# Scores, linear outputs and chunk sums by pairs on row halves, forget sums broadcast from DRAM, and norm sums added on GpSimd

## What was changed

It has six parts.

- Forget scores are made for two heads at a time. Head 2j lies in rows 0 to 63 and head 2j+1 in rows 64 to 127 of one tile, and the two matmuls of each piece, one per row half and each to a bank of its own, stand next to each other. The copy of queries and keys (`spread`) is one operation instead of two, and the zeroing of the other halves goes.
- The forget sums of the keys go to a tensor in DRAM and are read back to all 128 partitions; GpSimd adds the mask to them for each head (`fox_base`), and VectorE adds that tile instead of the mask.
- Linear outputs (`gla_o`) are made for two heads, and chunk sums (`gla_u`) for two chunks at a time, again with neighbouring matmuls on different row halves and in different banks.
- The decay sums of the delta rule are spread once (`dg_gb`) and no longer a second time by chunks (`dg_gc`); VectorE reads them from the first bank, in two more operations by row halves for each of the two tiles, and a bank less is held.
- At the two layer norms GpSimd adds six of the eight tiles, where each tile had a matmul; at three of the RMS norms it adds all eight, where it added six. The number of sum matmuls goes from 8 to 3 and from 3 to 1.
- The durations that the planner assumes are changed for these stages, so that the fixed order is another.

```diff
-PRE = 6
+PRE = {"ln1": 6, "rms": 6, ("down", 0): 6, ("down", 1): 8, ("down", 2): 6, ("out", 0): 8, ("out", 1): 8}
...
-        if square and n < PRE:
+        if n < PRE[site]:
             if n:
                 yield from need(*[("pre_sum", site, j) for j in order[site][1:n]])
                 yield from do("pre_sum", site, k)
-            if n < PRE - 1:
+            if n < PRE[site] - 1:
...
-        yield from grab(("dg_gc", g))
         yield from do("dg_gb", g)
-        r = yield from do("dg_decays", g)
-        give(("dg_gc", g), "dg_decays", 4 * r - 1)
+        yield from do("dg_decays", g)
...
-        yield from grab(("dg_u", g), 3)
+        yield from grab(("dg_u", g), 2)
...
-        o.lands(("fox_c_there", l), 0.2)
+        go(forget_spread(l))
         yield from grab(("forget", l))
         yield from do("forget_turn", l)
         yield from do("forget_cols", l)
         give(("forget", l), "forget_v", 6 * (l + 1))
+
+    def forget_spread(l):
+        yield o.now + 2.2
+        put("fox_spread", l)
+        o.lands(("fox_c_there", l), 5.0)
...
-        for c in range(5):
-            yield from grab(("gla_u", l, c))
-            yield from do("gla_u", l, c)
-            go(gla_state(l, c))
+        for i, pair in enumerate(((0,), (1, 2), (3, 4))):
+            yield from grab(("gla_u", l, pair[0]), len(pair) - 1)
+            if i:
+                yield from grab(("gla_u", l, pair[1]))
+            yield from do("gla_u", l, i)
+            for c in pair:
+                go(gla_state(l, c))
         yield from need(("gla_state", l, 4), ("scaled", l, "gq", 0), ("scaled", l, "gq", 1))
-        for h in range(GLA_HEADS):
-            yield from grab(("gla_o", l, h), 2)
-            yield from do("gla_o", l, h)
-            go(norm_out(l, h, ("gla_o", l, h)))
+        for i in range(GLA_HEADS // 2):
+            yield from grab(("gla_o", l, 2 * i), 2)
+            yield from grab(("gla_o", l, 2 * i + 1), 1)
+            yield from do("gla_o", l, i)
+            for h in (2 * i, 2 * i + 1):
+                go(norm_out(l, h, ("gla_o", l, h)))
...
+    def fox_base(l, h):
+        yield from need(("fox_c_there", l))
+        if h >= NFOX:
+            yield from need(("fox_out", l, (h - NFOX) // 2))
+        yield from do("fox_base", l, h)
+
     def fox_pair(l, j):
+        for h in (2 * j, 2 * j + 1):
+            go(fox_base(l, h))
+        yield from need(("spread", l, "fq", j), ("spread", l, "fk", j))
+        if j:
+            yield from need(("fox_base", l, 2 * j))
+        yield from grab(("fox", l, 2 * j), 3)
+        yield from grab(("fox", l, 2 * j + 1), 2)
+        yield from do("fox_scores", l, j)
         for h in (2 * j, 2 * j + 1):
             go(fox_head(l, h))
...
-        j = h // 2
-        yield from need(("spread", l, "fq", j), ("spread", l, "fk", j), ("fox_c_there", l))
-        if h >= NFOX:
-            yield from need(("fox_out", l, (h - NFOX) // 2))
-        yield from grab(("fox", l, h), 2)
-        yield from do("fox_scores", l, h)
-        yield from need(("forget_cols", l))
+        yield from need(("forget_cols", l), ("fox_base", l, h))
...
+        def tile_summed(site, k):
+            if site == "ln1":
+                return "mix", at("mix", k)
+            if site == ("down", 0):
+                return "down", at("down", 0, NG - 1, k)
+            return "sum_square", at("sum_square", site, k)
...
-        fqx, fkx = part(G0, 8, LEN2), part(G0 + 2176, 8, LEN2)
-        by_parity = lambda x: x.rearrange("p (j r) t -> p r j t", r=2)
-        EXTRA = (64, 0)
+        fq, fk, fsum = part(G0, 4, LEN2), part(G0 + 1088, 4, LEN2), part(G0 + 2176, 8, LEN2)
...
                 sp.wait_ge("forget_v", 6 * l + 4)
-                sp.wait_ge("fox_zero", 6)
                 if l:
-                    sp.wait_ge("fox_scores", FOX_HEADS * l)
-                for r, row in enumerate(EXTRA):
-                    e.dma_start(by_parity(fkx)[row:row + 1, r, :, :], thin[4 * r:4 * r + 4, 4, :]).then_inc(S["fox_c"], 16)
+                    sp.wait_ge("fox_base", 3 * FOX_HEADS * l)
+                e.dma_start(forget_out[:, :], thin[0:8, 4, :]).then_inc(S["fox_c"], 16)
+
+            def fox_spread(l):
+                sp.wait_ge("fox_c", 32 * l + 16)
+                e.dma_start(fsum, forget_out.rearrange("h t -> (h t)").rearrange("(o n) -> o n", o=1).broadcast_to([P, FOX_HEADS * LEN2])).then_inc(S["fox_c"], 16)
...
-                b, c = enter("dg_gb", g), enter("dg_gc", g)
-                rows = g_rows.rearrange("p (a r j) -> p r a j", a=2, r=2)
+                b = enter("dg_gb", g)
                 pe.wait_ge("rows_v", 6)
                 for hh in range(2):
-                    mm(b[:, hh * SEQ:(hh + 1) * SEQ], C("ident", 1, rows=8, at=2 * g + hh).broadcast_to([8, P]), g_rows)
-                for hh in range(2):
-                    for r in range(2):
-                        t = mm(c[half(r), hh * P:(hh + 1) * P], C("ident", 1, rows=8, at=2 * g + hh).broadcast_to([8, CH]), rows[:, r])
+                    t = mm(b[:, hh * SEQ:(hh + 1) * SEQ], C("ident", 1, rows=8, at=2 * g + hh).broadcast_to([8, P]), g_rows)
...
-                if site == "ln1":
-                    pe.wait_ge("mix", k + 1)
-                    src = Xs[:, k, :]
-                elif site == ("down", 0):
-                    pe.wait_ge("down", at("down", 0, NG - 1, k))
+                T = SEQ if site in ("ln1", ("down", 0)) else LEN2
+                if k == o.order[site][0]:
+                    pe.wait_ge("pre_sum", at("pre_sum", site, o.order[site][PRE[site] - 1]))
+                    src = sq[:, k, 0:T]
+                elif T == SEQ:
+                    pe.wait_ge(*tile_summed(site, k))
                     src = Xs[:, k, :]
                 else:
-                    pe.wait_ge("sum_square", at("sum_square", site, k))
-                    if k == o.order[site][0]:
-                        pe.wait_ge("pre_sum", at("pre_sum", site, o.order[site][PRE - 1]))
+                    pe.wait_ge(*tile_summed(site, k))
                     src = sq[:, k, :]
-                T = src.shape[1]
                 summed = o.sums[site]
                 mm(b[:, 0:T], C("ones"), src, k == summed[0], k == summed[-1]).then_inc(S["x_sum"], 1)
 
...
-            def gla_u(l, c):
-                j = 0 if c == 0 else 1 + (c - 1) // 2
-                r0 = 0 if c == 0 else CH * ((c - 1) % 2)
-                n = META if c == 0 else CH
-                b = enter("gla_u", l, c)
+
+            def gla_u(l, i):
+                chunks = (0,) if i == 0 else (2 * i - 1, 2 * i)
+                n = META if i == 0 else CH
+                b = [enter("gla_u", l, c) for c in chunks]
                 pe.wait_ge("gla_k_kept", 4 * (l + 1))
                 pe.wait_ge("tokens_kept", 2 * max(at("tokens_keep", l, "gv", m) for m in range(4)))
                 for h in range(GLA_HEADS):
-                    i, o0 = h // 2, 64 * (h % 2)
-                    t = mm(b[o0:o0 + 64, i * P:(i + 1) * P], gkt[r0:r0 + n, j, h * 64:(h + 1) * 64], gvt[r0:r0 + n, j, h * P:(h + 1) * P])
+                    for r in range(len(chunks)):
+                        rows = slice(CH * r, CH * r + n)
+                        t = mm(b[r][half(h), (h // 2) * P:(h // 2 + 1) * P], gkt[rows, i, h * 64:(h + 1) * 64], gvt[rows, i, h * P:(h + 1) * P])
                 t.then_inc(S["gla_u"], 1)
 
-            def gla_o(l, h):
-                i, o0 = h // 2, 64 * (h % 2)
-                b = enter("gla_o", l, h)
+
+            def gla_o(l, i):
+                b = [enter("gla_o", l, 2 * i + r) for r in range(2)]
                 pe.wait_ge("gla_state", 2 * at("gla_state", l, 4))
                 pe.wait_ge("scaled", scaled_rank(l, "gq", i))
                 for c in range(5):
                     a, n = (0, META) if c == 0 else (META + (c - 1) * CH, CH)
-                    t = mm(b[:, a:a + n], hist[o0:o0 + 64, 2 * c + i, :], gq[o0:o0 + 64, i, a:a + n])
+                    for r in range(2):
+                        t = mm(b[r][:, a:a + n], hist[half(r), 2 * c + i, :], gq[half(r), i, a:a + n])
...
-            def fox_scores(l, h):
-                b = enter("fox", l, h)
-                pe.wait_ge("scaled", max(at("spread", l, "fq", h // 2), at("spread", l, "fk", h // 2)))
-                pe.wait_ge("fox_zero", 6)
-                pe.wait_ge("fox_c", 16 * 2 * (l + 1))
+
+            def fox_scores(l, j):
+                b = [enter("fox", l, 2 * j + r) for r in range(2)]
+                pe.wait_ge("scaled", max(at("spread", l, "fq", j), at("spread", l, "fk", j)))
                 for at_, (a, w), n, tile, mask_at in PIECES:
-                    t = mm(b[0:w, at_:at_ + n], fqx[:, h, a:a + w], fkx[:, h, 0:n])
+                    for r in range(2):
+                        t = mm(b[r][0:w, at_:at_ + n], fq[half(r), j, a:a + w], fk[half(r), j, 0:n])
...
-                dst = fqx if name == "fq" else fkx
+                dst = fq if name == "fq" else fk
```

(95 more changed lines are left out.)

## The computation

```python
def gla_chunk_causal(q, k, v, log_a):          # 16 meta tokens are chunk 0, then four chunks of 64
    ...
    u_r, decay_r = chunk_kv_summary(k_r, v_r, a_r)   # the chunk sums: u[c] = sum_s diag(b_end / b_s) k_s v_s^T
    def step(s, inp):
        u_c, d_c = inp
        s = d_c[..., None] * s + u_c
        return s, s
    ...
    o_r = jnp.einsum('bhntk,bhnkv->bhntv', q_r, states)  # the linear outputs

def forgetting_attention(q, k, v, log_f):      # softmax(q k^T / sqrt(d) + c_t - c_s) v over s <= t
    c = jnp.cumsum(log_f.astype(jnp.float32), axis=1)
    ...
        logits = (jnp.einsum('bqhd,bkhd->bhqk', q_b, kf)
                  + c_b[..., None] - c_k[:, :, None, :])
        logits = jnp.where(key_pos[None, :] <= q_pos[:, None], logits, -jnp.inf)
    ...

def chunk_gated_delta_rule(q, k, v, g, beta):
    g = jnp.cumsum(g, axis=-1)                 # decay sums within a chunk of 64
    diff = g[..., :, None] - g[..., None, :]
    decay = jnp.where(causal, jnp.exp(jnp.where(causal, diff, 0.0)), 0.0)
    ...

def rms_norm(x, g):
    y = xf * lax.rsqrt(jnp.mean(xf * xf, axis=-1, keepdims=True) + EPS)
```

## Where the time went without the edit

| | before |
|---|---|
| median of 3 executions | 1366.9 us |
| lowest and highest | 1365.16 and 1366.92 us |
| the profiled execution's own time | 1366.58 us |
| its span | 1364.8 us |
| TensorE busy | 1312.9 us (96%) |
| VectorE busy | 924.4 us (68%) |
| ScalarE busy | 782.1 us (57%) |
| GpSimd busy | 502.0 us (37%) |
| mean share of the DMA queue of the loads | 50.6% |

### Its profile

One profiled execution on the slowest core, in us unless ns is written; L12 is line 12 of the kernel. 1 busy time (PEld: TensorE's weight loads), 2 busy tenths in 40 slices (PEclk: granted clock), 3 DMA queues, 4 the chain that ended last, 5 costly groups with the idle time before them and its releaser, 6 DMA issues.

```text
span 1364.8 us, 27661 instructions
## 1 busy us (share of the span) xinstructions
PE 1312.9 (96%) x11272; PEld 1255.5 (92%) x11272; DVE 924.4 (68%) x1536; ACT 782.1 (57%) x1460; POOL 502.0 (37%) x521
## 2 busy tenths in 40 slices
PE   6898999999999799999899999999999999999997
PEld 6898888888999799999887989999999898999997
DVE  6886685866466797767784458667578445876765
ACT  2554655644564565645667567546468656764643
POOL 0699999892032241302125031304042403140403
PEclk9899999999999999999989999999999999999999
DMA  9766544452555256665413345555554243566551
GB/s 384 260 225 225 188 160 133 152 159 79 170 185 175 89 171 212 187 180 155 148 51 105 125 137 164 178 172 181 153 177 146 85 132 102 178 191 187 182 164 58
DMA packets 63502, 221.92 MB, mean 163 GB/s; under 512 B 7904, under 2 KB 10000, under 8 KB 62352
## 3 DMA queue, kind: packets, MB, share of 16 engines
q1 hardware_dynamic: 63376, 220.15, 50.6%
HBM read 219.06 MB, written 1.05 MB: 161 GB/s over the span
## 4 chain that ended last, share of the span: by engine, by line
PE 84%; POOL 7%; DVE 5%; ACT 1%; DMA 1%; SPq 1%; issue 1%; DVEq 0%; POOLq 0%; ACTq 0%
PE bank L1443 81%; POOL w_ada_late L2774 3%; PE bank L1446 2%; POOL arena L2776 2%; DVE weights_lo L2222 2%; DVE arena L2230 1%; SPq L1391 1%; POOL arena L2811 1%; DMA arena<-in_w_early 1%; DMA w_ada_late<-in_w_late 0%; ACT arena L1806 0%; DVE residual L2230 0%; POOL arena L2772 0%; DVE residual L2222 0%; DVE small L2686 0%
## 5 line engine op out<-in xcount | busy, mean ns | idle before, releaser
L2222 DVE TENSOR_TENSOR weights_lo<-raw_weights,weights_hi 128x1024 fp32r<-128x1024 f32 (+1 forms) x367 | 456.8, 1248 | 233.6 <-ACT weights_hi L1812 233.2
L1812 ACT CAST weights_hi<-raw_weights 128x1024 fp32r<-128x1024 f32 (+1 forms) x367 | 378.5, 1033 | 373.4 <-PE bank L1443 363.9
L1443 PE MATMUL bank<-hin_hi,weights_hi 128*128 128x256 f32 (+2 forms) x1576 | 469.0, 298 | 9.7 <-POOL hin_lo L2741 4.4
L1443 PE MATMUL bank<-hin_hi,weights_lo 128*128 128x256 f32 (+2 forms) x1576 | 452.6, 287 | 0.0
L1443 PE MATMUL bank<-hin_lo,weights_hi 128*128 128x256 f32 (+2 forms) x1576 | 451.5, 286 | 0.0
L1443 PE MATMUL bank<-u_hi,weights_hi 128*128 128x256 f32 (+3 forms) x1312 | 379.6, 289 | 9.5 <-POOL u_lo L2741 6.4
L1443 PE MATMUL bank<-u_lo,weights_hi 128*128 128x256 f32 (+3 forms) x1312 | 373.2, 284 | 0.0
L1443 PE MATMUL bank<-u_hi,weights_lo 128*128 128x256 f32 (+3 forms) x1312 | 373.1, 284 | 0.0
L1443 PEld LDWEIGHTS bank<-hin_hi,weights_hi 128*128 128x128 f32 x1576 | 302.8, 192 | 20.1 <-issue 10.7
L1443 PEld LDWEIGHTS bank<-hin_lo,weights_hi 128*128 128x128 f32 x1576 | 302.9, 192 | 1.2 <-issue 0.5
L1443 PEld LDWEIGHTS bank<-hin_hi,weights_lo 128*128 128x128 f32 x1576 | 302.6, 192 | 0.0
(11 more groups left out here) (148 smaller groups left out, 1077.7 us busy)
## 6 DMA issues: line engine op xcount, KB each, us to landing
raw_weights<-in_weights SPq DMA_DIRECT2D x343, 512.0 KB, 3.7
w_ada_late<-in_w_late SPq DMA_DIRECT2D x32, 512.0 KB, 3.8
raw_weights<-in_weights SPq DMA_DIRECT2D x24, 384.0 KB, 3.0
arena<-in_w_early SPq DMA_DIRECT2D x8, 1024.0 KB, 11.6
arena<-in_bias SPq DMA_DIRECT2D x8, 256.0 KB, 3.6
residual<-in_x SPq DMA_DIRECT2D x1, 1024.0 KB, 13.9
out_x<-residual SPq DMA_DIRECT2D x8, 128.0 KB, 2.0
constants<-in_consts SPq DMA_DIRECT2D x1, 952.0 KB, 15.5
```

Of the source, the lines that this page charges most:

```text
L1443: return e.matmul(dst, left, right, start=start, stop=stop, skip_group_check=skip)
L1812: e.copy(unit_hi(i), unit_raw(i)).then_inc(S["split_hi"], 1)
L2222: return e.tensor_tensor(dst, a, b, op)
```

## Measured

The kernel now needs 1.1% less time.

The kernel after takes 1350.22 us (median of 4 executions, 1349.27 to 1351.18), the kernel before 1366.61 us (median of 4). The ratio is 0.9885, with a 95% interval from 0.9873 to 0.9897: 16.4 us faster. The forecast was 1346 us, between 1338 and 1356.

A forecast was written before the change was run, and what follows sets the result against it. TensorE, busy in 1312.9 of 1364.8 us, was taken to bound the kernel wherever the change acts. Five savings sum to 22.9 us, with 2 us given back, for a forecast of 1346 us, between 1338 and 1356.

The forecast's parts named there:

- chunk sums: Linear attention's chunk sums on TensorE: eight chunks of 0.65 us pair up, saving 2.3 us.
- linear outputs: Linear outputs on TensorE: eight heads of 1.25 us; small matmuls pair less well, saving 4 of 10 us.
- That TensorE bounds the parts: Wherever the change acts, TensorE is the limit, so its saved time comes off the span unless a new wait appears.
- forget scores: Forget attention's scores on TensorE: sixteen heads take 15.8 us; pairing on row halves saves 7.5 us.
- second decay rows: The second set of decay rows on TensorE goes, saving 2.0 of its 2.6 us.
- norm sums: Sum matmuls at the norms: ten of 256 columns and six of 272 go from TensorE, saving 7.1 us.
- what is given back: Norm tiles about 1 us late at three norms and a shifted fixed order: 2 us; GpSimd and DVE have idle time.
- The strongest way to a slower time: Row-half pairs do not overlap; DRAM trip and GpSimd additions hold banks, TensorE waits 15 us per layer: 1375 us; slower 0.03.

## Looking back

### Why the prediction was right, and where it was off

**What made the kernel faster.** The change takes 23.6 us of busy time from the engine that bounds the kernel: TensorE went from 1312.9 to 1289.3 us. The largest part, about 11 us, is the overlap of neighbouring matmuls on different row halves and in different banks. The scores of two heads take 1.05 us and took 1.98; with the same instructions in another order, so that the two row halves no longer alternate, they take 2.08 us. The linear outputs of two heads take 1.26 us and in the other order 1.97. That is 1.03 us in each of 8 pairs and 0.71 in each of 4. With that order for scores and linear outputs, in a kernel without GpSimd's mask additions, the time rose from 1346.3 to 1365.0 us, and by 12 us between executions at like granted clock (one execution of the slower kernel at 0.985 against two at 0.985 and 0.986). This is the main cause of the outcome, and it is shown. Whether the row halves or the banks make the overlap was not separated.

**A gain for another reason.** The prediction had the chunk sums save time by pairs on row halves. They saved 2.4 us, but they do so in either order: one chunk's 8 records took 0.59 us, two chunks' 16 records take 0.59 us alternating and 0.61 us when the row halves do not alternate. A group of such small matmuls has a cost that hardly depends on how many there are, and joining two groups saves one such cost. The linear outputs hold some of this too: two heads apart took 2.51 us, joined but not alternating 1.97, alternating 1.26. So about 4.4 us of the gain come from joining groups, which the prediction did not name.

**That TensorE bounds the parts.** The prediction took TensorE's time one to one off the span, with 2 us given back. Of the 23.6 us of busy time 15.4 came off the span. It had read TensorE as busy for 58 to 60 of every 60 us where the change acts; the stretch from 640 to 700 us, where the second block's attention starts, had 52.6 of 60 and a mean granted clock of 0.89, and was left out.

**The terms of the sum.** The prediction said 22.9 us in all:

| part | forecast, us | measured, us | how |
|---|---|---|---|
| forget scores | 7.5 | 7.4 | 16 heads of 0.99, now 8 pairs of 1.05 |
| linear outputs | 4.0 | 5.0 | 8 heads of 1.25, now 4 pairs of 1.26 |
| chunk sums | 2.3 | 2.4 | 8 of 0.59, now 4 pairs of 0.59 |
| second decay rows | 2.0 | up to 2.6 | the group is gone; no run puts it back |
| norm sums | 7.1 | 5.7 | busy time with the old sums put back |
| together | 22.9 | 23.1 | TensorE's busy time fell by 23.6 |

For the scores the prediction halves 15.8 us and writes 7.5 where half is 7.9. The estimate that small matmuls pair less well was too careful: the linear outputs halve, for the two reasons above. The norm sums were counted too high by 1.4 us. The errors nearly cancel, and that is luck.

The Trainium skill, "TensorEngine Tiling (Array Packing)", Key Properties, says that different tiles of the array can load weights and multiply in parallel. The trace agrees: 12 records cover 1.05 us when the row halves alternate and 2.08 us when they do not.

**The step that failed: what is given back.** The prediction allowed 2 us for delays and the shifted order. It is 8.2 us of new idle time (51.9 to 60.1 us), which is why the time is 1350.2 and not 1346. The largest part, 3.0 us, lies at the start of the first layer with its forget attention (676 to 760 us), where TensorE's waits went from 5.8 to 8.8 us; in the forget attention itself they went from 0.9 to 4.7.

- 2.5 us there hang on the forget sums and the mask additions on GpSimd. The additions of five heads take 8.79 us and hold back the scaling that the transposes wait for. With the read left out and the additions cut to one column TensorE was busy for 39.97 of the 40 us in which it was busy for 37.47, and the kernel took 1346.3 us.
- The prediction asked only whether GpSimd had idle time on average (24 us of 60 busy). It had; but the additions stand on a chain, forget sums to DRAM and back, additions, maximum, exponential, scaling, transposes, and they delay it.
- TensorE's waits for the low parts of the output units' inputs, made on GpSimd, grew by 3.1 us (6.4 to 9.5). They stay at 9.6 us without the read and the additions and fall to 7.8 with the old norm sums. What makes the rest of them is open.
- With the old sums put back TensorE was busy 5.7 us more and idle 4.1 us less, and the kernel took 1352.6 us. Moving sums to GpSimd thus gained about 2 us, not 7. At the second layer's output units and norm (1120 to 1170 us) TensorE's waits are 2.5 us before, 4.2 after, and 3.3 with the old sums. The fixed order differs in that run as well, so not all of the 4.1 us need be the sums'.
- The rest is short waits that were not taken apart. Those for GpSimd's late sums in the first block, 7.5 us against 6.4, are no evidence for a cost of the change: in kernels whose first block is that of the kernel after they are between 5.4 and 7.9 us.

**The strongest way to a slower time** was that row halves would not overlap and the trip would hold banks, 1375 us. That figure still has the 22.9 us of gain in it, with 30 us of waits; without the overlap it would be higher. The first half is refuted above. The second half is smaller and different: the trip itself costs nothing more here. With the read of the forget sums left out and GpSimd's additions kept, the kernel was slower (1356.9 us). GpSimd then made its additions beside VectorE's scans, one of which took 4.07 us instead of 0.71, and the mean granted clock was lower. With the additions held until the scans were done it took 1350.0 us, as with the trip. One of its four executions took 1356.8 us at a low clock and without a slow scan, so how much of the difference is the collision is not shown.

**The clock.** The prediction has no term for it. From 675 to 700 us the mean granted clock was 0.73 before and 0.86 after. At its two levels of 1.2 and 2.4 GHz this is 13.5 us at the lower level against 7, so up to 3 us of TensorE's 23.6 may be the clock's and not the change's; the table's 23.1 us, most of it from rows at the higher level, leaves little room for it. Both stretches begin behind TensorE's waits at the start of the second block. The times say the same: four executions of the kernel before at a mean of 0.986 or 0.987 took 1362.05 to 1364.47 us, and the kernel after took 1349.27 to 1351.18 us at 0.986 and 0.987. That is 13 us, where the medians differ by 16.4. Whether the change itself raises the clock, no run separates.

### What to carry to other kernels

Where float32 matmuls use only 64 rows of the array, put two of them on different row halves and in different banks next to each other in the instruction order: for the scores it is the alternation that halves the time, not the smaller contraction. Join small groups of such matmuls into one where the data allow it: that alone halved the chunk sums, from 1.18 to 0.61 us for two. When work goes from the bounding engine to an idle one, price the move by the chain that the moved work joins, not by the idle share of the engine that takes it: 5.7 us of TensorE's norm sums, moved to GpSimd, were worth about 2 us. Look also at which operations of the neighbour engine the moved work will run beside.

### What the runs showed of the hardware

A scan of VectorE on 8 or 128 rows of 272 columns takes 0.71 to 0.73 us alone. While GpSimd adds two SBUF tensors it took 4.05 and 4.07 us in two kernels, and 1.00 and 1.17 us in two other places of the same kernels; a scaling of VectorE with two SBUF tensors took 2.69 us instead of 0.49. With the additions held behind the scans all scans took 0.71 to 0.72 us again. The Trainium skill, "SBUF — State Buffer", Who interferes with whom, tells of a port pair that VectorE and GpSimd share as an exclusive lock, taken by an operation of VectorE with two SBUF inputs against one of GpSimd that reads SBUF. The trace agrees that GpSimd's additions hold such operations of VectorE up. It shows more than a wait for one instruction: beside the scan of 4.07 us GpSimd's 15 additions took 9.32 us, 0.62 us each, and the scan's extra 3.4 us spans about five of them.

A group of small matmuls on 64 rows and 64 columns of the array cost nearly the same with 8 records (0.59 us from its start to the next product) as with 16 (0.59 to 0.61 us).

The time of one and the same kernel goes with the granted clock. With the additions held back, one execution took 1356.76 us at a mean of 0.979 and the others 1349.09 to 1350.84 us at 0.986 and 0.987. In a kernel whose TensorE is busy for 96% this is 7 us, as much as a whole part of this change.
